# The first stage of a decoder step: x and v weights loaded in halves, h made by token ranges, modulation slabs redistributed

### What does this kernel compute?

```python
mod = (c @ w_mod + b_mod)[:, None, :]                 # w_mod (1024, 6144)
sh1, sc1, g1, sh2, sc2, g2 = jnp.split(mod, 6, axis=-1)
h = _rmsnorm(x, norm1_g) * (1 + sc1) + sh1
proj = h @ w_in                                       # w_in (1024, 8192)
u, v, gb, gc, xin, pin, ga, gg, gates = jnp.split(proj, SPLITS, axis=-1)
v = _layernorm(jax.nn.gelu(v), a_ln_g, a_ln_b)        # 512 columns
...   # four mixers, their gates, the output projection, x = x + g1 * mo
...   # second norm, top-2 of 32 experts in blocks of 128 tokens, x = x + g2 * moe, last norm
```

### What was edited?

x is loaded in two halves of `k`, each with its semaphore, and the v weights in two halves, behind slabs 1 and 4. Of the modulation constants only the two slices that the first third uses are loaded ahead of slab 6; the other two come behind slab 7. The sum of squares is multiplied on PE behind slab 1, the row of rstd behind slab 2. h is made in three ranges of tokens (256, 256 and 512), in each for all `k`: f32 and low part by DVE, high part by ACT, nothing by GpSimd; the sample columns are made last. Tiles 2, 4 and 8 wait for the ranges. Slabs 8 to 23 are multiplied behind the tiles as `slabs_after` says. GpSimd's first weight split waits for the second modulation step alone, and that step stands behind tile 5 of DVE's loop. Two semaphores for the stored tails become one, with the same two waits.

```diff
         tail_p = c("tail_p").rearrange("p (c n) -> p c n", c=KW)
         smp = c("smp").rearrange("p (a n) -> p a n", a=2)
 
+        H_PARTS = (slice(0, 256), slice(256, 512), slice(512, LP))
+
         def sbf(n, off=0, width=T):
             return S[:, n * SW + off:n * SW + off + width]
 
...
             def load_slab(j):
                 sp.dma_start(slab[j], A["w_mod"][j]).then_inc(slab_in[j if j < 8 else j % 4], 16)
 
-            sp.dma_start(xT, A["xT"]).then_inc(x_in, 16)
+            for a in range(2):
+                ks = slice(a * KD // 2, (a + 1) * KD // 2)
+                sp.dma_start(xT[:, ks, :], A["xT"][:, ks, :]).then_inc(x_in[a], 16)
+
+            def load_wv(a):
+                half = slice(a * KD * W // 2, (a + 1) * KD * W // 2)
+                sp.dma_start(m[:, half], A["early"][:, half]).then_inc(wv_in[a], 16)
+
+            const = A["mod_const"].rearrange("p (s n) -> p s n", s=4)
             for j in range(8):
                 load_slab(j)
+                if j == 1:
+                    load_wv(0)
                 if j == 4:
-                    sp.dma_start(m[:, 0:KD * W], A["early"][:, 0:KD * W]).then_inc(wv_in, 16)
-                if j == 6:
-                    sp.dma_start(mod_const[:, :, :], A["mod_const"].rearrange("p (s n) -> p s n", s=4)).then_inc(const_in, 16)
+                    load_wv(1)
+                if j == 5:
+                    for s in (0, 3):
+                        sp.dma_start(mod_const[:, s, :], const[:, s, :]).then_inc(const_in, 16)
+            sp.dma_start(mod_const[:, 1:3, :], const[:, 1:3, :]).then_inc(early_in, 16)
             rawf = raw[:, :, :].rearrange("p a n -> p (a n)")
             sp.dma_start(m[:, KD * W:EARLY_LOADED], A["early"][:, KD * W:]).then_inc(early_in, 16)
             sp.dma_start(rawf, A["w_mix"][0]).then_inc(raw_in, 16)
...
                 if j == 8:
                     sp.wait_ge(wv_lo, 2)
                 elif j == 10:
-                    for a in range(2):
-                        sp.wait_ge(h_lo_done[a], KD // 2)
+                    sp.wait_ge(h_lo_done, 3 * KD + 1)
                 elif j >= 12:
                     sp.wait_ge(slab_used, j - 3)
                 load_slab(j)
...
 
             for j in range(8):
                 mod_slab(j)
-                if j == 2:
+                if j == 1:
 
                     pe.wait_ge(sq_added, KD - 1)
                     for t in range(TILES):
                         at, n = tile_rows(t)
                         mmi = pe.matmul(ps[0:n, 0, t:t + 1], sbf(2, at, n), ones[:, 0:1], start=True, stop=True)
                     mmi.then_inc(sq_prod, 1)
-                if j == 3:
+                if j == 2:
 
                     pe.wait_ge(rstd_ready, 1)
                     for t in range(TILES):
...
                         mmi = pe.matmul(ps[:, 3 + t // 4, (t % 4) * P:(t % 4) * P + n], st[0:n, t:t + 1].to_broadcast([n, P]),
                                         ident[0:n, 0:n], start=True, stop=True)
                     mmi.then_inc(rstd_row, 1)
+            slabs_after = [(8,), (9,), (), (10, 11), (12, 13, 14), (15, 16, 17), (18, 19, 20), (21, 22, 23), ()]
             pe.wait_ge(mod_ready, 1)
             for n in range(4):
                 mmi = pe.transpose(ps[:, 7, n * P:(n + 1) * P], mod_rows[0][:, n * P:(n + 1) * P], ident)
...
                     pe.wait_ge(evac[0], 1)
                 elif t > 1:
                     pe.wait_ge(evac[t % 2], (1 if t % 2 == 0 else 0) + t // 2)
+                if t in (2, 4, 8):
+                    pe.wait_ge(h_lo_done, {2: 2 * KD, 4: 3 * KD, 8: 3 * KD + 1}[t])
                 for k in range(KD):
                     if t == 0:
                         pe.wait_ge(wv_lo, 1 + k // 4)
-                        pe.wait_ge(h_lo_done[k % 2], k // 2 + 1)
+                        pe.wait_ge(h_lo_done, k + 1)
                     for x, (l, w) in enumerate(((h_hi, wvh), (h_hi, wvl), (h_lo, wvh))):
                         mmi = pe.matmul(ps[0:n, 3 * (t % 2), :], l[:, k, at:at + n], w[:, k, :],
                                         start=(k == 0 and x == 0), stop=(k == KD - 1 and x == 2))
                 mmi.then_inc(v_prod, 1)
-                if t < 8:
-                    mod_slab(8 + 2 * t)
-                    mod_slab(9 + 2 * t)
+                for j in slabs_after[t]:
+                    mod_slab(j)
 
             def group(q, s, before, rh, rl, nk):
 
...
 
         @block.scalar
         def _(act):
-            act.wait_ge(x_in, 16)
             act.wait_ge(small_in, 16)
             for k in range(KD):
+                if k % (KD // 2) == 0:
+                    act.wait_ge(x_in[k // (KD // 2)], 16)
                 if k >= 2:
                     act.wait_ge(sq_added, max(1, k - 2))
                 act.activation(sbf(k % 2), xT[:, k, :], ACT.Square).then_inc(sq_ready, 1)
+
+            def wv_high(a):
+                half = slice(a * KD * W // 2, (a + 1) * KD * W // 2)
+                act.wait_ge(wv_in[a], 16)
+                act.activation(y_hi[:, half], e("wv")[:, half], ACT.Copy).then_inc(wv_hi, 1)
+
+            wv_high(0)
             act.wait_ge(rstd_in, 1)
             act.activation(st[:, 0:TILES], st[:, 0:TILES], ACT.Sqrt).then_inc(rstd_ready, 1)
-            act.wait_ge(wv_in, 16)
-            for a in range(2):
-                half = slice(a * KD * W // 2, (a + 1) * KD * W // 2)
-                act.activation(y_hi[:, half], e("wv")[:, half], ACT.Copy).then_inc(wv_hi, 1)
+            wv_high(1)
 
             act.wait_ge(h_f32, 1)
+            for part in H_PARTS:
+                for k in range(KD):
+                    act.activation(h_hi[:, k, part], xT[:, k, part], ACT.Identity, bias=modT[:, k, 0:1],
+                                   scale=modT[:, 8 + k, 0:1]).then_inc(h_hi_done, 1)
+            act.wait_ge(h_f32, 3 * KD + 1)
             act.activation(h_hi[:, :, LP:T], h_f[:, :, LP:T], ACT.Copy).then_inc(h_hi_done, 1)
-            for k in range(KD):
-                act.activation(h_hi[:, k, 0:LP], xT[:, k, 0:LP], ACT.Identity, bias=modT[:, k, 0:1],
-                               scale=modT[:, 8 + k, 0:1]).then_inc(h_hi_done, 1)
+
             def split_hi(pr, s, wait=True):
 
                 act.wait_ge(raw_in, 16 * (pr + 1))
...
                 pool.wait_ge(wv_hi, a + 1)
                 pool.tensor_tensor(y_lo[:, half], e("wv")[:, half], y_hi[:, half].bitcast(F32), ALU.subtract
                                    ).then_inc(wv_lo, 1)
-            for k in range(1, KD, 2):
-                pool.wait_ge(h_f32, k + 2)
-                pool.wait_ge(h_hi_done, k + 2)
-                pool.tensor_tensor(h_lo[:, k, :], h_f[:, k, :], h_hi[:, k, :].bitcast(F32), ALU.subtract
-                                   ).then_inc(h_lo_done[1], 1)
-            pool.wait_ge(early_in, 16)
+            pool.wait_ge(early_in, 32)
 
             pool.affine_select(out=aws, in_=aws, compare_op=ALU.is_ge, fill=0.0, base=0,
                                pattern=[[0, KW], [1, P]], channel_multiplier=-1).then_inc(masked, 1)
...
                                    w_hi[:, s, :, :].rearrange("p k n -> p (k n)").bitcast(F32), ALU.subtract
                                    ).then_inc(lo_done, 1)
 
+            pool.wait_ge(mod_ready, 2)
+            split_lo(0, 0, False)
             pool.wait_ge(mod_ready, 3)
-            split_lo(0, 0, False)
             split_lo(0, 1, False)
             with pool.Fori(1, N_GROUPS // 2) as i:
                 for s in range(2):
...
 
             dve.wait_ge(slab_used, 8)
             dve.wait_ge(small_in, 16)
-            dve.wait_ge(const_in, 16)
+            dve.wait_ge(const_in, 32)
             modulation(0, 64)
             dve.wait_ge(mod_turned, 1)
             link(cp(modT.rearrange("p (j n) v -> p n j v", j=4),
                     ps[:, 7, :].rearrange("p (n j v) -> p n j v", n=4, v=32)[:, :, :, 0:NV]))
             dve.wait_ge(scaled, KD + 1)
+
+            def h_low(at, where):
+
+                dve.wait_ge(h_f32, at + 1)
+                dve.wait_ge(h_hi_done, at + 1)
+                tt(h_lo[where], h_f[where], h_hi[where].bitcast(F32), SUB).then_inc(h_lo_done, 1)
+
+            for c_, part in enumerate(H_PARTS):
+                for k in range(KD + 1):
+                    if k < KD:
+                        ts(h_f[:, k, part], xT[:, k, part], modT[:, 8 + k, 0:1], modT[:, k, 0:1], MUL, ADD).then_inc(h_f32, 1)
+                    if k:
+                        h_low(c_ * KD + k - 1, (slice(None), k - 1, part))
             hs = h_f[:, :, LP:T]
             link(tt(hs, xT[:, :, LP:T], modT[:, 8:16, 1:NV], MUL))
             tt(hs, hs, modT[:, 0:8, 1:NV], ADD).then_inc(h_f32, 1)
-            for k in range(KD):
-                hk = h_f[:, k, :]
-                ts(hk[:, 0:LP], xT[:, k, 0:LP], modT[:, 8 + k, 0:1], modT[:, k, 0:1], MUL, ADD).then_inc(h_f32, 1)
-                if k % 2:
-                    dve.wait_ge(h_f32, k + 1)
```

(29 more changed lines are left out.)

### Where does the old version spend its time?

The page is one execution under the profiler, slowest core; times in us unless marked ns, Lnnn a source line. Parts: engine busy times, 40 slices in busy tenths (PEclk is TensorE's granted clock), DMA queues, the critical chain, the costliest instruction groups (busy, mean ns, idle before and its releaser), DMA issues.

```text
span 1768.1 us, 21657 instructions
## 1 busy us (share of the span) xinstructions
PE 1591.5 (90%) x8140; PEld 1282.7 (73%) x8140; DVE 734.4 (42%) x873; ACT 394.6 (22%) x482; POOL 340.8 (19%) x213
## 2 busy tenths in 40 slices
PE   4799999999999999989999998995799999999920
PEld 2459999999999999779999986875444444444400
DVE  3531035775443888563232334655011111111147
ACT  3462111212111111213222122331111111111133
POOL 2202212222221322112222221000111111001044
PEclk9699999999999999999999999995899999999955
DMA  9551112231112222113232335223899999999753
GB/s 406 220 197 69 48 54 60 59 90 49 47 47 60 70 79 78 30 30 89 59 89 60 89 93 175 108 85 132 342 361 365 366 374 366 369 370 365 282 215 120
DMA packets 54086, 290.40 MB, mean 164 GB/s; under 512 B 6792, under 2 KB 6792, under 8 KB 38928
## 3 DMA queue, kind: packets, MB, share of 16 engines
q1 hardware_dynamic: 40592, 241.06, 38.6%
q0 software_dynamic: 7984, 28.91, 4.2%
q10 hardware_dynamic: 5472, 19.93, 2.8%
HBM read 239.80 MB, written 50.79 MB: 164 GB/s over the span
## 4 chain that ended last, share of the span: by engine, by line
PE 80%; DVE 6%; issue 6%; POOL 3%; ACT 3%; DMA 3%; POOLq 0%; ACTq 0%; DVEq 0%; SPq 0%
PE ps L630 44%; PE ps L808 15%; PE ps L819 8%; PE ps L719 5%; POOL w_lo L1119 2%; PE ps L793 2%; DVE we L1605 1%; PE ps L751 1%; DMA raw<-w_out 1%; ACT S L929 1%; ACT w_hi L874 1%; PE ps L741 1%; PE ps L683 1%; PE ps L615 1%; DMA G<-xT 1%
## 5 line engine op out<-in xcount | busy, mean ns | idle before, releaser
L1119 POOL TENSOR_TENSOR w_lo<-raw,w_hi 128x1024 fp32r<-128x1024 f32 x92 | 223.3, 2428 | 750.0 <-ACT w_hi L874 687.0
L630 PE MATMUL ps<-h_hi,w_hi 128*128 128x344 f32 x1440 | 308.0, 322 | 15.5 <-POOL w_lo L1119 9.7
L630 PE MATMUL ps<-h_lo,w_hi 128*128 128x344 f32 x1440 | 306.3, 321 | 0.0
L630 PE MATMUL ps<-h_hi,w_lo 128*128 128x344 f32 x1440 | 304.7, 320 | 0.0
L808 PE MATMUL ps<-we,xgT 128*128 128x512 f32 x608 | 269.2, 596 | 0.0
L630 PEld LDWEIGHTS ps<-h_hi,w_hi 128*128 128x128 f32 x1440 | 241.3, 188 | 22.3 <-issue 22.2
L630 PEld LDWEIGHTS ps<-h_lo,w_hi 128*128 128x128 f32 x1440 | 244.0, 189 | 0.0
L630 PEld LDWEIGHTS ps<-h_hi,w_lo 128*128 128x128 f32 x1440 | 240.7, 188 | 0.0
L808 PEld LDWEIGHTS ps<-we,xgT 128*128 128x128 f32 x608 | 113.4, 192 | 128.4 <-issue 128.4
L1293 DVE SCALAR_TENSOR_TENSOR G<-G,sm 128x1024 f32<-128x1024 f32 x120 | 183.9, 1532 | 20.8 <-DVE G L1293 18.8
L874 ACT ACTIVATE w_hi<-raw 128x1024 fp32r<-128x1024 f32 x92 | 97.0, 1055 | 212.2 <-PE ps L630 208.2
(11 more groups left out here) (241 smaller groups left out, 1672.8 us busy)
## 6 DMA issues: line engine op xcount, KB each, us to landing
we<-w_exp SPq DMA_DIRECT2D x38, 2048.0 KB, 12.9
we<-w_exp SPq DMA_DIRECT2D x38, 1024.0 KB, 7.4
raw<-w_gate SPq DMA_DIRECT2D x32, 768.0 KB, 5.2
y_scratch<-yb ACTq DMA_DIRECT2D x38, 512.0 KB, 12.5
y_scratch<-zeros SPq DMA_DIRECT2D x64, 256.0 KB, 5.3
raw<-w_mix SPq DMA_DIRECT2D x14, 1024.0 KB, 4.9
h_f_area<-w_mod SPq DMA_DIRECT2D x8, 1024.0 KB, 21.9
m<-w_mod SPq DMA_DIRECT2D x8, 1024.0 KB, 6.8
```

Of the source, the lines that this page charges most:

```text
L630: mmi = pe.matmul(ps[:, 3 * s + a, 0:TT], w[:, s, k, :], rr[:, k, a, :], start=(k == 0 and x == 0), stop=(k == nk - 1 and x == 2))
L1119: pool.tensor_tensor(w_lo[:, s, :, :].rearrange("p k n -> p (k n)"), raw[:, s, :], w_hi[:, s, :, :].rearrange("p k n -> p (k n)").bitcast( ...
```

### How long did it take before?

| | before |
|---|---|
| measured runs, us | 1765.88, 1766.01, 1769.23; median 1766.01 |
| profiled execution, us from the first to the last instruction | 1768.1 |
| PE busy | 1591.5 us, 90% of the span |
| PE weight load busy | 1282.7 us, 73% |
| DVE, ACT, GpSimd busy | 734.4, 394.6, 340.8 us |
| DMA | 290.40 MB, mean 164 GB/s |
| granted TensorE clock, mean | 0.948 of full speed |

### What happened to the run time?

Run time went down by 0.68%.

| | before | after |
|---|---|---|
| measured, median us | 1765.95 (1763.68 to 1769.23, 4 runs) | 1754.04 (1753.26 to 1754.95, 4 runs) |
| ratio, with 95% interval | | 0.9932 (0.9918 to 0.9946) |
| profiled execution, us | 1768.1 | 1752.6 |
| start of the first mixer group, us | 134.34 | 125.01 |
| granted clock, mean | 0.948 | 0.955 |

The kernel is 11.9 us faster. The table's fourth line is the finest mark for the first stage: the instant at which the mixers' first group starts on PE. It came 9.33 us earlier. Another 1.5 us lies just behind it: in the trace before, the clock was granted at half for 3.4 us from 135.2 us on, in the one after it was not, and the output projection starts at 1055.3 and at 1044.5 us, 10.8 apart. The two profiled spans differ by 15.5 us, 4.7 more than that.

What follows compares the result with a forecast made beforehand. The first 135 us were taken as bound by the chain from slab 7 through modulation and h to tile 0; 12 us there plus 1 to 2 us from the split, passed on by PE as 13 us, gave 1753 us (1748 to 1758).

Steps and rivals of the forecast that it cites:

- The gain lies in the order by ranges: First stage: first range ready after some 5 us, so PE does tiles 0, 1 and slabs 8, 9 while h is made.
- GpSimd leaves h, 19 us instead of 20: Making of h: DVE alone needs about 16 us of passes plus an estimated 3 us of overhead, 19 instead of 20.
- The loads bring h forward by about 2 us: Before h: later constants bring slab 7 about 1 us forward, x is scaled earlier; h starts about 47, not 49.
- From 67 us seven tiles and 14 slabs in 53.6 us, end 120.6: PE after tile 0's gelu: 7 x 5.8 + 7 x 1.85 us; end 120.6 instead of near 132.5, 12 us gained.
- The forecast's other side: v tiles: four slab buffers and ACT's five-us chain hold PE, clock falls; over 2 us lost per tile, 1768 us.
- The first split no longer waits for the last slab, which hides 1 to 2 us: End of first stage: GpSimd's split before the mixers' first group starts earlier, hiding another 1 to 2 us.
- The queue can bring three slabs per tile: Slab loads behind v tiles: 2.8 us of matmuls and 3 MB in about 8.5 us, which the queue can bring.

### Why the time was forecast rightly and its main reason was wrong

**The main cause is that GpSimd left the making of h.** The kernel before with this one change, everything else as it was, took 1757.9 us against 1766.9 in the same comparison, and its first mixer group started 7.04 us earlier (127.30 instead of 134.34), of which 0.53 us are an earlier start of h in that trace. By the 95% interval of the ratio the time fell by 5.7 to 11.5 us. The other way round, in the changed kernel with h made in one piece instead of three ranges of tokens, GpSimd's part put back moved the first group from 123.91 to 130.15. So the step is worth 6.5 and 6.4 us, counted from the start of h. The whole change brought 9.33 us at that mark and 11.9 us in the time. No run made h in ranges with GpSimd in it, so what the step is worth beside the ranges is not measured.

How GpSimd cost this much is in the trace of the kernel before. Its DVE and GpSimd rows of one turn, two `k` long (start, duration, instruction):

```profile
55.42 1.22 DVE L1231 TENSOR_TENSOR h_lo<-h_f_area,h_hi 128x1032 fp32r<-128x1032 f32 x1
56.56 3.60 DVE L1227 TENSOR_SCALAR h_f_area<-G,sm 128x1024 f32<-128x1024 f32 x2
60.08 1.22 DVE L1231 TENSOR_TENSOR h_lo<-h_f_area,h_hi 128x1032 fp32r<-128x1032 f32 x1
```

```profile
55.58 3.31 POOL L1106 TENSOR_TENSOR h_lo<-h_f_area,h_hi 128x1032 fp32r<-128x1032 f32 x1 [1.35 <-DVE h_f_area L1227]
```

and the durations of DVE's f32 pass in it (least, median, greatest, ns):

```profile
L1227 DVE TENSOR_SCALAR h_f_area<-G,sm x8: 801/808/2962, 49.1 to 64.0; 128x1024 f32<-128x1024 f32 x8
```

Five of the eight passes take about 0.81 us. The other three, each of which runs beside one of GpSimd's subtractions, take 2.87 to 2.96. GpSimd's subtraction is issued at 55.58 under DVE's low part, which ends at 56.64, and ends at 58.89; DVE's two f32 passes, 1.53 us when nothing is beside them, end at 60.16. Read as one engine at a time, everything fits: GpSimd is held until 56.64 and works for 2.25 us, near the 2.38 that its first subtraction took, issued when DVE's low part was all but done, and the 2.43 that its splits of the mixers' weights take on average; then DVE works for 1.27 us. So a turn is 1.22 + 2.25 + 1.27 less an overlap of 0.08, 4.66 us for two `k`; with DVE alone it is twice 1.86. GpSimd's 2.25 us did not run beside DVE, they stood in its way, where a DVE pass of 1.22 us does the same. The Trainium skill, page "SBUF — State Buffer", section "Who interferes with whom", says that DVE and GpSimd share a pair of ports under an exclusive lock, and that DVE's two-input operations and its fast modes for one input (2-port modes) contend with GpSimd for it; the trace agrees in both directions, with 3.31 us for GpSimd under a two-input pass and up to 2.96 instead of 0.81 for DVE's one-input pass.

The rest is the clock. With GpSimd in h, PE had three half-clock matmuls for each `k`, 1.6 us long, and then waited 0.6 to 0.8 us, and the granted clock stayed at half, 1.2 GHz, from 43.0 to 73.8 us. With DVE alone the same three matmuls were followed by a wait of 0.25 us, and the clock rose to 2.4 GHz at 58.9, in the middle of tile 0. The windows of the kernel before, and of the same kernel without GpSimd in h:

```profile
50.00:60.00 10.00, 5.82 (x11) 3.32 (x12) 9.92 (x7) 9.77 (x9) 5.69 (x2) 0.50 0.23 99
60.00:70.00 10.00, 7.17 (x18) 3.44 (x20) 5.96 (x5) 0.01 (x1) 7.18 (x3) 0.50 0.08 12
```

```profile
50.00:60.00 10.00, 7.41 (x15) 3.81 (x15) 9.92 (x12) 9.24 (x9) 0.00 (x0) 0.56 0.23 99
60.00:70.00 10.00, 8.02 (x40) 4.72 (x41) 6.03 (x10) 4.18 (x7) 0.00 (x0) 1.00 0.51 196
```

The 7.04 us add up from the two chains. 0.53 is the earlier start. 3.95 is h itself, whose last `k` reaches PE 4.48 us earlier. The clock gives 2.57: 0.69 in the last three matmuls of tile 0, 1.72 in the two slabs behind it (1.85 instead of 3.57 us) and 0.16 in tile 1.

**The gain lies in the order by ranges: wrong.** The forecast had PE do tiles 0 and 1 of v and two slabs of modulation weights while the rest of h is made. It did so, by 64.46 us. But the gelu of tile 0 stands on ACT behind all of h, sample columns included, and PE cannot start tile 2 before it. PE waited 4.65 us, the clock fell to half for 6.8 us, and tiles 2 and 3 took 13.75 us instead of 11.5. Besides, 48 short passes keep DVE busy for 22.3 us where 16 long ones need 16.1. The changed kernel with h made in one piece started its first group 1.10 us earlier than with three ranges (0.5 us, counted from the start of h), and its time, 1755.6 us, is not told apart from the 1754.0 with three. The ranges as built bring nothing. With the 8 sample columns made first instead of last, so that ACT is free for tile 0 at 60.3 us, the wait shrank to 1.3 us, the clock stayed full and the first group started at 119.30, 4.6 us ahead of the one range; the time, 1751.4 us, is not told apart from the others.

**GpSimd leaves h, 19 us instead of 20: right as a sum, and it hid the main term.** The forecast had the two durations (0.77 us alone, 1.59 on average beside GpSimd). It added 16 us of passes and an estimated 3 us for the cutting into pieces, and so saw 1 us in both together. From the first f32 pass to the last low part of the prompt tokens, h took 19.1 us before and 19.8 in the changed kernel. But with GpSimd out and no cutting it took 15.2 us in the kernel before and 15.7 in the changed one. So the step that the forecast took for 1 us brings 4 us in h, and the clock besides, and the cutting gives 4 back. h in ranges was whole at 67.4 with its sample columns, not at 66.

**The loads bring h forward by about 2 us: right.** The turned modulation is copied at 46.20 us instead of 48.31, and the first f32 pass starts at 46.54. With the loads alone put back, the first group starts 2.3 us later and the kernel takes 1757.2 us; in that trace h began 3.5 us later, and a shorter half-clock spell took a part of it back.

**From 67 us seven tiles and 14 slabs in 53.6 us, end 120.6: too early by 3.7 us.** PE started at 69.11, since ACT's table load of 1.28 us and the gelu's 0.70 were not in the sum, and needed 55.2 us, with 2.25 us of half clock in the first two tiles. The forecast's other side, that ACT's chain holds PE and the clock falls in the gaps with over 2 us lost at each tile, came true once, at tile 2, and at no later tile.

**The first split no longer waits for the last slab, which hides 1 to 2 us: right.** Ahead of the first group PE waits 0.8 us instead of 1.8. **The queue can bring three slabs per tile: right**, no tile after the fourth waits. But this redistribution is needed mainly because of the ranges. With h in one piece and GpSimd out of it, old and new places differ by 1.2 us at the first group, and 1.0 of them is the wait for the split. With the ranges, and with two slabs behind each tile again, and the old wait for the split, PE waited 8.7 us for slabs 10 and 11, the first group started at 131.03 and the time was 1762.2.

The sum at the first group, with the start of h taken out of the differences: 6.5 for GpSimd, 2.1 for the loads, 1.0 for the hidden split, less 0.5 for the ranges, is 9.1 of the 9.33 us. The time moved by 11.9. The forecast had about 13 us already at the first group, 3.7 too many. That its time came so near is in part luck: 1.5 us of half clock behind the first group are gone, which it had not foreseen, and 1.1 us of the 11.9 are not told apart from the spread of the runs.

### What carries over to other kernels?

Where DVE and GpSimd share an elementwise job, compare the longest and the median duration of DVE's passes: if single ones are much longer than the rest, GpSimd's share runs instead of DVE's work and not beside it, and a slower engine's help can make both slower. A head start for PE counts only up to the next thing that it needs; before cutting a stage into ranges, follow the first consumer's output (here a gelu behind all of h on ACT) to see where PE stops again, and count the clock that the stop costs. A right total is no proof of its terms: undo them one by one.

### What was not expected of the hardware?

- The granted clock rose in the middle of tile 0 while PE did three half-clock matmuls, 1.6 us long, in each 1.86 us (at 58.9 us in the kernel before with GpSimd out of h, at 53.1 in the changed kernel with h in one range). It did not rise with the same three in each 2.33 us until PE ran without gaps (at 73.8 us in the kernel before, at 71.0 with one range and GpSimd in h).
- An idle stretch of 4.65 us on PE was accompanied and followed by 6.8 us at half clock, of which 1.7 lay in the stretch itself. A stretch of 1.8 us before the first mixer group was followed by 3.4 us at half clock in the kernel before and in the changed one with the slabs as before, and by none in the kernel before with GpSimd out of h.
- Beside GpSimd a DVE pass over 64 columns took 2.37 us instead of 0.22 (the sample columns, in the changed kernel with one range and GpSimd back in h).
